# Gate products of the parallel merge as three products of rounded parts and remainders

## The chip, the cores and the metric

The kernel runs on the 8 cores of one Trainium2 chip. The time is the device time of the slowest core in microseconds (us). Every core computes 128 of the 1024 output rows. No core waits for another: each reads the sequence up to its own rows and repeats the work on keys and values that precedes them.

## The reference

The block is layer norm, a mixer with two branches that gates merge, a residual with layer norm, an expert layer (PEER), and a last residual with layer norm. What matters for this change, cut from the reference:

```python
proj = jnp.einsum('bld,dn->bln', h, w_in)            # pool, q, k, v, z, b, a, gate_pool, gate_delta
y_a = jnp.einsum('blc,cd->bld', y_pool, w_br_pool)   # pooled branch
y_b = jnp.einsum('blc,cd->bld', o, w_br_delta)       # gated delta rule branch, o * silu(z)
merged = jax.nn.sigmoid(gate_pool) * y_a + jax.nn.sigmoid(gate_delta) * y_b
return jnp.einsum('bld,de->ble', merged, w_out)
```

The gates are 2 x 1024 columns of `proj` for the core's own 128 rows: a product of a 128 x 1024 matrix with a 1024 x 2048 matrix, all in float32, followed by a sigmoid.

## The kernel before, in words

The program is a chain of six stages: the first layer norm (`embed_norm_phase`), keys and values for the whole sequence (`keys_values_phase`), the projections of the core's own rows (`own_phase`), the chunked delta rule (`delta_phase`), the merge and residual (`mix_phase`), and the experts (`experts_phase`). Each stage writes one instruction stream per engine by hand, with semaphores between them, and ends with a barrier at which all five engines arrive: the next stage starts when the last engine has come through its list. A DMA counts for its engine until it is issued, not until it has landed.

`own_phase` has two parts. First come 20 blocks (`OWN_KINDS`: 4 pool, then q and z in turn four times, 4 q, 4 z), each a product of a 1024 x 128 weight block with `hT_win`, the transposed own rows with 16 rows before them (144 columns). The weights come through a ring of 6 buffers of 512 KB, the first two of them loaded in the stage before: SyncE (SP) issues block n when block n - 6 has been multiplied. ScalarE (ACT) takes each result out of PSUM, VectorE (DVE) convolves or pools it. Beside that ACT issues 20 small stores of the diagonal inverses (`z_skewed`) in blocks 1 to 10.

Then come the gates: 8 groups of 256 columns, 8 float32 matmuls each (L840), the weights in a ring of 4 buffers of 1 MB that SP fills once the last of the 20 blocks is issued (L787). ACT applies the sigmoid of each group (L896). In front of the first four sigmoids ACT issues two DMAs each (L984, L985, `load_inverse`): the blocks `an` and `zt` of chunks 0 to 3 that the delta stage reads first. PE may start group g only when the sigmoid of group g - 2 has freed its PSUM bank (L838).

`keys_values_phase` already computes its products in the way that the change brings to the gates: ACT rounds each weight block into a float32r tile (L550), DVE subtracts it for the remainder (L622), and PE multiplies high by high, high by low and low by high parts (L535).

The function that issues the delta blocks reads 128 rows of 256 numbers with this pattern, whose outermost dimension is 2:

```python
ap=[[SKEWED // 2, 2], [PAIRS * CHUNK, CHUNK], [1, PAIRS * CHUNK]]
```

Of the kernel before, what the change touches and what calls it, by code (L numbers as in the profile page):

```python
# [738 lines left out]
def own_phase(nc, k, io):  # L739
# [11 lines left out]
    AHEAD, BUFS = len(k["w_own"]), 6  # L751
    GATE, GBUFS = 256, 4
    GATES = 2 * D // GATE
    with Phase(nc, "own") as ph:
# [3 lines left out]
        WG = [ph.sb(f"wg{u}", [P, DB, GATE]) for u in range(GBUFS)]  # L758
# [16 lines left out]
        sig = {n: ph.sem(n) for n in ("mm", "gates", "taken", "conv", "silu", "sq", "ss", "ss_read", "scaled", "pooled", "mixed", "mixed_read", "sigmoid",  # L775
# [7 lines left out]
        def _(sp):  # L783
            def load_gates(g):
                if g >= GBUFS:
                    sp.wait_ge(sig["gates"], g - GBUFS + 1)
                sp.dma_start(WG[g % GBUFS][:], io["w_gates"][g].rearrange("p (b c) -> p b c", c=GATE)).then_inc(g_in[g % GBUFS], 16)  # L787

# [10 lines left out]
            for g in range(GATES):  # L799
                load_gates(g)  # L800

# [5 lines left out]
        def _(pe):  # L807
# [27 lines left out]
            for g in range(GATES):  # L835
                pe.wait_ge(g_in[g % GBUFS], 16 * (g // GBUFS + 1))
                if g >= 2:
                    pe.wait_ge(sig["sigmoid"], g - 1)  # L838
                for b in range(DB):
                    last = nc.tensor.matmul(MG[g % 2][:, 0:GATE], k["hT_win"][:, b, LEAD:], WG[g % GBUFS][:, b, :], start=b == 0, stop=b == DB - 1)  # L840
# [3 lines left out]
        def _(act):  # L844
            exp = lambda out, x, scale=1.0: nc.scalar.activation(out, x, ACT.Exp, scale=scale)

            def silu_q(n):
# [6 lines left out]
                nc.scalar.activation(SQ[n % 2][:].rearrange("p (c t) -> p c t", t=CHUNK), q, ACT.Square).then_inc(sig["sq"], 1)  # L854

# [4 lines left out]
            for n, kind in enumerate(OWN_KINDS):  # L860
# [21 lines left out]
                if q_at(n - 2) is not None:  # L882
                    silu_q(q_at(n - 2))
            act.wait_ge(sig["ss_read"], 1)
# [5 lines left out]
            for g in range(GATES):  # L890
                if g == 0:
                    act.wait_ge(z_stored, 16 * SLOTS_16 * PAIRS)
                if g < DELTA_RING:
                    load_inverse(act, k, io, g)
                act.wait_ge(sig["gates"], g + 1)
                nc.scalar.activation(k["merge_gates"][:, g * GATE:(g + 1) * GATE], MG[g % 2][:, 0:GATE], ACT.Sigmoid).then_inc(sig["sigmoid"], 1)  # L896

        @block.vector
        def _(dve):
# [23 lines left out]

            def pool_group(g):
# [12 lines left out]
            for n, kind in enumerate(OWN_KINDS):  # L937
# [4 lines left out]
                elif kind == "q":  # L942
                    convolve(q_at(n))
            dve.wait_ge(sig["ss"], HEADS)
# [839 lines left out]
```

## Time and profile before

| | us |
|---|---|
| median of 3 runs | 1003.88 (1001.56 to 1007.12) |
| the profiled execution's own time | 1009.97 |
| its span on the slowest core, core 2 | 1008.1 |
| spans of all cores | 994.9 to 1008.1 |
| PE busy | 807.5 (80%) |
| DVE busy | 553.5 (55%) |
| ACT busy | 244.9 (24%) |
| POOL busy | 293.8 (29%) |

Times within the span are counted from the first instruction of core 2, the slowest. The busy shares are averages over six stages with different limits, so they do not say what a change in one stage is worth. The 40 slices of the page, each 25.2 us, show the stages one after the other; `own_phase` is in slices 12 to 16, the expert stage begins in slice 24:

```profile
PE   1698999999979968999988788767666757676675
PEclk9999899999978866889999988998887879787899
DMA  6272122332078630011167929999999999999995
GB/s 195 61 81 74 46 47 70 70 71 84 1 232 219 216 117 9 27 37 38 36 252 258 351 85 349 342 337 342 336 340 336 342 331 342 337 331 343 338 341 200
```

Each digit is a share in tenths; PEclk is the clock that TensorE was granted, in tenths of 2.4 GHz; the last line is what the DMA engines of the core moved.

### The profile page before, as it was taken

The page shows a single profiled execution, that of the slowest core. Times are in us where ns is not written, and L with a number is a line of the kernel's source. Part 1 is how long each engine was busy: PE and PEld are TensorE (multiplying, and loading weights), DVE is VectorE, ACT ScalarE, POOL GpSimd, SP SyncE. Part 2 cuts the span into 40 slices and gives each one's busy share as a digit, 9 for nine tenths or more (in the row PEclk, how much of TensorE's full clock was granted, in tenths as well). Part 3 has the DMA queues.
Part 4 walks back from the last instruction along what each step waited for, and adds up shares of the span by engine and source line. Part 5 has one row for each costly group of instructions (what it writes and reads, how often), then busy time and mean ns, then how long its engine had stood idle before and what let it go on. Part 6 is the DMA issues. An engine that isn't in the chain of part 4 may idle for free. (4 is left out here: it accounts for less than half of the span.)

```text
span 1008.1 us, 13554 instructions; the slowest of 8 cores (994.9 to 1008.1 us)
## 1 busy us (share of the span) xinstructions
PE 807.5 (80%) x5186; PEld 585.1 (58%) x5186; DVE 553.5 (55%) x1238; ACT 244.9 (24%) x534; POOL 293.8 (29%) x290
## 2 busy tenths in 40 slices
PE   1698999999979968999988788767666757676675
PEld 1478998999979756888873386323222323232232
DVE  5924666668833003677763263846565646554444
ACT  3534343422232201223221113311111111211111
POOL 6520021200000004577740022443333434233330
PEclk9999899999978866889999988998887879787899
DMA  6272122332078630011167929999999999999995
GB/s 195 61 81 74 46 47 70 70 71 84 1 232 219 216 117 9 27 37 38 36 252 258 351 85 349 342 337 342 336 340 336 342 331 342 337 331 343 338 341 200
DMA packets 64676, 200.64 MB, mean 199 GB/s; under 512 B 31188, under 2 KB 37844, under 8 KB 46692
## 3 DMA queue, kind: packets, MB, share of 16 engines
q0 software_dynamic: 18432, 134.23, 38.8%
q1 hardware_dynamic: 27316, 61.71, 20.3%
q10 hardware_dynamic: 18864, 3.84, 1.9%
q8 instruction: 42, 0.69, 0.3%
q14 instruction: 22, 0.18, 0.1%
HBM read 194.21 MB, written 5.55 MB: 198 GB/s over the span
## 5 line engine op out<-in xcount | busy, mean ns | idle before, releaser
L1527 PE MATMUL peer_acc<-peer_rows,peer_diag 128*128 128x512 f32 x176 | 93.6, 691 | 39.5 <-ACT peer_diag L1567 39.5
L1527 PE MATMUL peer_acc<-kT,peer_diag 128*128 128x512 f32 x168 | 88.7, 676 | 42.2 <-ACT peer_diag L1567 42.2
L1527 PE MATMUL peer_acc<-vT,peer_diag 128*128 128x512 f32 x168 | 87.7, 670 | 27.8 <-ACT peer_diag L1567 27.8
L1527 PEld LDWEIGHTS peer_acc<-peer_rows,peer_diag 128*128 128x128 f32 x176 | 38.3, 223 | 94.4 <-ACT peer_diag L1567 47.7
L1527 PEld LDWEIGHTS peer_acc<-kT,peer_diag 128*128 128x128 f32 x168 | 35.5, 218 | 93.5 <-ACT peer_diag L1567 52.1
L535 PE MATMUL kv_m<-hT_hi,kv_wh 128*128 128x348 f32 x360 | 82.2, 337 | 0.0
L1619 DVE SCALAR_TENSOR_TENSOR peer_rows<-peer_rows,h_own 128x1024 f32<-128x1024 f32 x44 | 53.2, 1224 | 51.2 <-DMA peer_rows<-in_peer_uv,peer_idx 51.0
L1527 PEld LDWEIGHTS peer_acc<-vT,peer_diag 128*128 128x128 f32 x168 | 35.3, 216 | 78.4 <-issue 42.5
L1619 DVE SCALAR_TENSOR_TENSOR vT<-vT,h_own 128x1024 f32<-128x1024 f32 x42 | 51.2, 1228 | 51.4 <-DMA vT<-in_peer_uv,peer_idx 51.3
L1489 POOL DMA_INDIRECT peer_rows<-in_peer_uv,peer_idx x44 | 50.0, 1137 | 100.8 <-PE peer_acc L1527 83.1
L1619 DVE SCALAR_TENSOR_TENSOR kT<-kT,h_own 128x1024 f32<-128x1024 f32 x42 | 51.1, 1224 | 48.0 <-DMA kT<-in_peer_uv,peer_idx 48.0
L535 PE MATMUL kv_m<-hT_lo,kv_wh 128*128 128x348 f32 x360 | 76.9, 322 | 0.0
L535 PE MATMUL kv_m<-hT_hi,kv_wl 128*128 128x348 f32 x360 | 76.7, 321 | 0.0
L1049 POOL TENSOR_TENSOR delta_m<-an,const_between 128x512 f32<-128x512 f32 x34 | 42.6, 1274 | 109.1 <-POOLq L100 107.1
L1562 ACT ACTIVATE peer_gelu<-peer_hid 128x4 f32<-128x4 f32 (+2 forms) x36 | 7.4, 206 | 273.7 <-DVE vT L1619 99.0
L1489 POOL DMA_INDIRECT vT<-in_peer_uv,peer_idx x42 | 48.9, 1165 | 70.1 <-PE peer_acc L1527 62.8
L1489 POOL DMA_INDIRECT kT<-in_peer_uv,peer_idx x42 | 45.2, 1075 | 77.9 <-PE peer_acc L1527 67.8
L631 DVE SCALAR_TENSOR_TENSOR conv<-kv_y,kv_taps,conv 128x1040 f32<-128x1040 f32 (+2 forms) x54 | 64.7, 1199 | 1.9
L535 PEld LDWEIGHTS kv_m<-hT_hi,kv_wh 128*128 128x128 f32 x360 | 60.9, 190 | 3.9 <-issue 0.4
L535 PEld LDWEIGHTS kv_m<-hT_lo,kv_wh 128*128 128x128 f32 x360 | 61.2, 190 | 0.0
L535 PEld LDWEIGHTS kv_m<-hT_hi,kv_wl 128*128 128x128 f32 x360 | 60.8, 189 | 0.0
L840 PE MATMUL own_mg<-own_wg,hT_win 128*128 128x256 f32 x128 | 38.2, 473 | 10.6 <-ACT merge_gates L896 10.6
(321 smaller groups left out, 1403.7 us busy)
## 6 DMA issues: line engine op xcount, KB each, us to landing
own_wg<-in_w_gates SPq DMA_DIRECT2D x8, 1024.0 KB, 8.9
w_kv<-in_w_kv SPq DMA_DIRECT2D x15, 512.0 KB, 4.0
own_w<-in_w_own SPq DMA_DIRECT2D x12, 512.0 KB, 5.5
kT<-in_x SPq DMA_DIRECT2D x8, 512.0 KB, 5.1
w_own<-in_w_own SPq DMA_DIRECT2D x8, 512.0 KB, 5.1
vT<-in_w_branches SPq DMA_DIRECT2D x1, 4096.0 KB, 20.3
mix_w_out<-in_w_out SPq DMA_DIRECT2D x1, 4096.0 KB
kT<-in_w_query SPq DMA_DIRECT2D x4, 1024.0 KB, 27.0
```

The costliest lines, as they stand in the source:

```text
L535: last = nc.tensor.matmul(M[u][:, c, 0:size_of(c)], w[:, b, :], k[h][:, b, BOUNDS[c]:BOUNDS[c + 1]], start=b == 0 and w is not wl and h == ...
L631: ins = stt(out=c, in0=y[:, j:j + size], scalar=taps[:, n, j:j + 1], in1=c, op0=ALU.mult, op1=ALU.add)
L840: last = nc.tensor.matmul(MG[g % 2][:, 0:GATE], k["hT_win"][:, b, LEAD:], WG[g % GBUFS][:, b, :], start=b == 0, stop=b == DB - 1)
L1049: mul = lambda out, a, b: nc.gpsimd.tensor_tensor(out, a, b, ALU.mult)
L1489: nc.gpsimd.indirect_dma_start(ROWS[s % RING], None, io["peer_uv"], bass.IndirectOffsetOnAxis(ap=IDX[:, s:s + 1], axis=0)).then_inc(rows_i ...
L1527: last = nc.tensor.matmul(ACC[:, c, :], DIAG[s % DIAGS][:], ROWS[s % RING][:, D + c * 512:D + (c + 1) * 512], start=False, stop=s == SLOTS ...
L1562: nc.scalar.activation(GEL[:, mine.start:mine.stop], HID[:, mine.start:mine.stop], ACT.Gelu).then_inc(sig["gelu"], 1)
L1619: stt(out=u, in0=u, scalar=1.0, in1=k["h1"][:], op0=ALU.mult, op1=ALU.mult, accum_out=HID[:, s:s + 1]).then_inc(sig["dot"], 1)
```

## The change

The gate products are written as three float32r products each, as in `keys_values_phase`, over 512 columns at once. The rows of h are split into `h_hi` and `h_lo` once, in block 6 and 7 of the first part. The gate weights come in 8 pieces of 1 MB: a piece is half of the 1024 input rows for 512 columns (`PARTS` = 2), so two pieces make a group, and there are four groups. For each piece ACT rounds (`gate_hi`), DVE subtracts (`gate_lo`), both into rings of 2, and PE runs 4 x 3 matmuls of 512 columns (`mm3`). The split of the first two pieces stands in blocks 14 and 18 of the first part.

The ring of weight blocks goes from 6 to 4 buffers, that of gate weights from 4 to 3. SP now issues three of the gate pieces between weight blocks, after blocks 8, 12 and 16, and frees a gate buffer after the split of its piece and no longer after its product. The eight DMAs of the delta blocks go from ACT to the end of SP's list, and the sigmoids are four, of 512 columns.

```diff
-    AHEAD, BUFS = len(k["w_own"]), 6
-    GATE, GBUFS = 256, 4
+    AHEAD, BUFS = len(k["w_own"]), 4
+    GATE, GBUFS, PARTS = 512, 3, 2
     GATES = 2 * D // GATE
+    PER = DB // PARTS
+    PIECES_G = GATES * PARTS
+    load_gates_at, split_at = {8: 0, 12: 1, 16: 2}, {14: 0, 18: 1}
...
-        WG = [ph.sb(f"wg{u}", [P, DB, GATE]) for u in range(GBUFS)]
+        WG = [ph.sb(f"wg{u}", [P, PER, GATE]) for u in range(GBUFS)]
+        GHI, GLO = ([ph.sb(f"g{n}{u}", [P, PER, GATE], F32R) for u in range(2)] for n in ("hi", "lo"))
+        h_hi, h_lo = (ph.sb(f"h_{n}", [P, DB, OWN], F32R) for n in ("hi", "lo"))
...
             def load_gates(g):
                 if g >= GBUFS:
-                    sp.wait_ge(sig["gates"], g - GBUFS + 1)
+                    sp.wait_ge(sig["g_lo"], g - GBUFS + 1)
...
             for n in range(BUFS, N):
                 sp.wait_ge(sig["mm"], n - BUFS + 1)
                 load_block(sp, k, io, "w_own", n)
-            for g in range(GATES):
+                if n in load_gates_at:
+                    load_gates(load_gates_at[n])
+            for g in range(len(load_gates_at), PIECES_G):
                 load_gates(g)
+            sp.wait_ge(z_stored, 16 * SLOTS_16 * PAIRS)
+            for c in range(DELTA_RING):
+                load_inverse(sp, k, io, c)
...
-            for g in range(GATES):
-                pe.wait_ge(g_in[g % GBUFS], 16 * (g // GBUFS + 1))
-                if g >= 2:
+            pe.wait_ge(sig["h_lo"], 1)
+            for p in range(PIECES_G):
+                g = p // PARTS
+                pe.wait_ge(sig["g_lo"], p + 1)
+                if g >= 2 and p % PARTS == 0:
                     pe.wait_ge(sig["sigmoid"], g - 1)
-                for b in range(DB):
-                    last = nc.tensor.matmul(MG[g % 2][:, 0:GATE], k["hT_win"][:, b, LEAD:], WG[g % GBUFS][:, b, :], start=b == 0, stop=b == DB - 1)
+                for i in range(PER):
+                    b = p % PARTS * PER + i
+                    last = mm3(nc, MG[g % 2][:], (h_hi[:, b, :], h_lo[:, b, :]), (GHI[p % 2][:, i, :], GLO[p % 2][:, i, :]), b == 0, b == DB - 1)
                 last.then_inc(sig["gates"], 1)
...
+            def gate_hi(p):
+                act.wait_ge(g_in[p % GBUFS], 16 * (p // GBUFS + 1))
+                if p >= 2:
+                    act.wait_ge(sig["gates"], p - 1)
+                nc.scalar.copy(GHI[p % 2][:], WG[p % GBUFS][:]).then_inc(sig["g_hi"], 1)
...
+                if n == 6:
+                    nc.scalar.copy(h_hi[:], k["hT_win"][:, :, LEAD:]).then_inc(sig["h_hi"], 1)
+                if n in split_at:
+                    gate_hi(split_at[n])
...
-            for g in range(GATES):
-                if g == 0:
-                    act.wait_ge(z_stored, 16 * SLOTS_16 * PAIRS)
-                if g < DELTA_RING:
-                    load_inverse(act, k, io, g)
-                act.wait_ge(sig["gates"], g + 1)
-                nc.scalar.activation(k["merge_gates"][:, g * GATE:(g + 1) * GATE], MG[g % 2][:, 0:GATE], ACT.Sigmoid).then_inc(sig["sigmoid"], 1)
+            for p in range(PIECES_G):
+                if p + 2 < PIECES_G:
+                    gate_hi(p + 2)
+                if p % PARTS == PARTS - 1:
+                    g = p // PARTS
+                    act.wait_ge(sig["gates"], p + 1)
+                    nc.scalar.activation(k["merge_gates"][:, g * GATE:(g + 1) * GATE], MG[g % 2][:], ACT.Sigmoid).then_inc(sig["sigmoid"], 1)
...
+            def gate_lo(p):
+                dve.wait_ge(sig["g_hi"], p + 1)
+                if p >= 2:
+                    dve.wait_ge(sig["gates"], p - 1)
+                tt(GLO[p % 2][:], WG[p % GBUFS][:], GHI[p % 2][:].bitcast(F32), ALU.subtract).then_inc(sig["g_lo"], 1)
...
+                if n == 7:
+                    dve.wait_ge(sig["h_hi"], 1)
+                    tt(h_lo[:], k["hT_win"][:, :, LEAD:], h_hi[:].bitcast(F32), ALU.subtract).then_inc(sig["h_lo"], 1)
+                if n - 1 in split_at:
+                    gate_lo(split_at[n - 1])
...
+            for p in range(2, PIECES_G):
+                gate_lo(p)
```

The order in which ACT runs the gate part before, after the last of the 20 blocks (`an` and `zt` are the delta blocks, `merge_gates` the sigmoids):

```order
L845 ACTIVATE rq<-own_lnq 128x8
L984 DMA an<-a_skewed 128x1x256
L985 DMA zt<-z_skewed 128x1x256
L896 ACT_TABLE_LOAD
L896 ACTIVATE merge_gates<-own_mg 128x256
L984 DMA an<-a_skewed 128x1x256
L985 DMA zt<-z_skewed 128x1x256
L896 ACTIVATE merge_gates<-own_mg 128x256
L984 DMA an<-a_skewed 128x1x256
L985 DMA zt<-z_skewed 128x1x256
L896 ACTIVATE merge_gates<-own_mg 128x256
```

and the same place of the changed kernel, where `own_ghi` is the rounded piece:

```order
L858 ACTIVATE rq<-own_lnq 128x8
L873 CAST own_ghi<-own_wg 128x2048 x2
L919 ACT_TABLE_LOAD
L919 ACTIVATE merge_gates<-own_mg 128x512
L873 CAST own_ghi<-own_wg 128x2048 x2
L919 ACTIVATE merge_gates<-own_mg 128x512
L873 CAST own_ghi<-own_wg 128x2048 x2
L919 ACTIVATE merge_gates<-own_mg 128x512 x2
```

The DMAs have left ACT; six of the eight casts stand there in their place, each pair ahead of a sigmoid.

SP's list from the last weight blocks to the end of the stage, before (`own_w` and `w_own` are buffers of the same ring, `own_wg` the gate weights):

```order
L365 DMA w_own<-in_w_own 128x1024 x2
L365 DMA own_w<-in_w_own 128x1024 x4
L365 DMA w_own<-in_w_own 128x1024 x2
L787 DMA own_wg<-in_w_gates 128x2048 x8
L97 UNCONDITIONAL_BRANCH
```

and in the changed kernel:

```order
L365 DMA w_own<-in_w_own 128x1024
L792 DMA own_wg<-in_w_gates 128x2048
L365 DMA w_own<-in_w_own 128x1024
L365 DMA own_w<-in_w_own 128x1024 x2
L792 DMA own_wg<-in_w_gates 128x2048 x5
L1020 DMA an<-a_skewed 128x1x256
L1021 DMA zt<-z_skewed 128x1x256
L1020 DMA an<-a_skewed 128x1x256
L1021 DMA zt<-z_skewed 128x1x256
L1020 DMA an<-a_skewed 128x1x256
L1021 DMA zt<-z_skewed 128x1x256
```

Three gate pieces now stand among the weight blocks (the last of them is shown), five behind them, and the eight DMAs of the delta blocks (six of them are shown) come last, in front of the branch to the barrier.

## Rows read from the trace of the kernel before

**Rows 1.** Spans and mean granted clock of the cores.
```profile
core 2: 1008.1 us, clock 0.897
...
core 5: 995.1 us, clock 0.904
```

**Rows 2.** Timeline of PE, gate part: start us, us, instruction, [idle before <-releaser].
```profile
337.58 12.78 PE L840 MATMUL own_mg<-own_wg,hT_win 128*128 128x256 f32 x48
355.70 6.04 PE L840 MATMUL own_mg<-own_wg,hT_win 128*128 128x256 f32 x16 [5.34 <-ACT merge_gates L896]
362.52 4.46 PE L840 MATMUL own_mg<-own_wg,hT_win 128*128 128x256 f32 x16 [0.79 <-ACT merge_gates L896]
371.41 14.96 PE L840 MATMUL own_mg<-own_wg,hT_win 128*128 128x256 f32 x48 [4.43 <-ACT merge_gates L896]
```

**Rows 3.** Timeline of ACT, gate part (ACTq is a DMA issue).
```profile
341.11 0.19 ACT L845 ACTIVATE rq<-own_lnq 128x8 f32<-128x8 f32 x1
...
344.65 10.47 ACTq L985 DMA_DIRECT2D zt<-z_skewed  x1
...
367.40 3.44 ACTq L985 DMA_DIRECT2D zt<-z_skewed  x1
...
382.21 0.39 ACT L896 ACTIVATE merge_gates<-own_mg 128x256 f32<-128x256 f32 x1 [3.82 <-PE own_mg L840]
386.41 0.38 ACT L896 ACTIVATE merge_gates<-own_mg 128x256 f32<-128x256 f32 x1 [3.81 <-PE own_mg L840]
```

**Rows 4.** Stretches: us, busy (instructions) of each engine, PEclk, DMA share, GB/s.
```profile
60.00:262.00 202.00, 194.35 (x1439) 186.53 (x1438) 128.51 (x186) 69.60 (x104) 23.95 (x26) 0.98 0.32 67
285.00:337.00 52.00, 49.69 (x340) 47.37 (x339) 15.12 (x47) 11.59 (x39) 0.00 (x0) 0.83 0.89 269
...
400.00:445.00 45.00, 44.11 (x670) 38.98 (x668) 30.49 (x72) 11.72 (x28) 25.07 (x24) 0.81 0.10 31
450.00:500.00 50.00, 48.48 (x873) 43.42 (x874) 39.02 (x94) 14.32 (x35) 36.42 (x35) 1.00 0.13 40
```

**Rows 5.** Timeline of PE in the keys and values stage.
```profile
240.45 0.64 PE L535 MATMUL kv_m<-hT_hi,kv_wl 128*128 128x348 f32 x3
240.92 0.64 PE L535 MATMUL kv_m<-hT_hi,kv_wh 128*128 128x348 f32 x3
```

**Rows 6.** Groups by line, each shape apart, of ACT and DVE.
```profile
L550 ACT CAST kv_wh<-w_kv 128x1024 fp32r<-128x1024 f32 x15 | 15.9, 1060 | 7.7 <-DMA w_kv<-in_w_kv 6.4 <-PEq L100 1.2
...
L622 DVE TENSOR_TENSOR kv_wl<-w_kv,kv_wh 128x1024 fp32r<-128x1024 f32 x15 | 18.4, 1226 | 49.6 <-ACT kv_wh L550 49.6
```

**Rows 7.** Timeline of SP in the delta stage.
```profile
427.25 0.48 SPq L984 DMA_DIRECT2D an<-a_skewed  x1
427.77 0.50 SPq L985 DMA_DIRECT2D zt<-z_skewed  x1
428.38 0.89 SPq L984 DMA_DIRECT2D an<-a_skewed  x1
429.31 3.67 SPq L985 DMA_DIRECT2D zt<-z_skewed  x1
443.27 0.48 SPq L984 DMA_DIRECT2D an<-a_skewed  x1
...
472.42 0.48 SPq L984 DMA_DIRECT2D an<-a_skewed  x1
...
486.56 0.48 SPq L984 DMA_DIRECT2D an<-a_skewed  x1
```

**Rows 8.** DMA queue of SP, 443 to 453 us: packets, MB, share of 16 engines.
```profile
q1 hardware_dynamic: 336, 0.34, 10.4%
```

**Rows 9.** Gate weights issued after 336 us, from issue to landing.
```profile
DMA to landing us min/median/max: 7.0/8.3/9.5
```

**Rows 10.** Weight blocks issued in 284 to 290 us, from issue to landing.
```profile
DMA to landing us min/median/max: 8.8/9.1/9.3
```

**Rows 11.** Timeline of PE, part of the 20 blocks.
```profile
305.05 5.02 PE L827 MATMUL own_m<-hT_win,own_w 128*128 128x144 f32 x32
...
310.36 5.02 PE L827 MATMUL own_m<-hT_win,own_w 128*128 128x144 f32 x32
```

More of the change, by code:

```diff
@@ L774, in own_phase @@
         consts_in, w_in, g_in = ph.sem("consts_in"), k["w_own_in"], ph.sems("g_in", GBUFS)
-        sig = {n: ph.sem(n) for n in ("mm", "gates", "taken", "conv", "silu", "sq", "ss", "ss_read", "scaled", "pooled", "mixed", "mixed_read", "sigmoid",
+        sig = {n: ph.sem(n) for n in ("h_hi", "h_lo", "g_hi", "g_lo", "mm", "gates", "taken", "conv", "silu", "sq", "ss", "ss_read", "scaled", "pooled", "mixed", "mixed_read", "sigmoid",
                                       "setup", "ln", "ln_half", "factors", "lnq", "q_exp", "q_factors")}
@@ L1739, in lay_out @@
     a["w_own"] = blocks(np.concatenate([w[:, c:c + P] for c in own], axis=1))
-    a["w_gates"] = blocks(w[:, g0:], 256)
+    gates = blocks(w[:, g0:], 512)
+    a["w_gates"] = gates.reshape(len(gates), P, 2, -1).transpose(0, 2, 1, 3).reshape(2 * len(gates), P, -1)
     a["w_ba"] = by_rows(w[:, b0:g0])
```

## The prediction

> **What bounds the kernel now.** I read the spans of the cores first, then the timelines of PE and ACT over the gate part, then the table of stretches, and last SP's own issues. Cores do not wait for each other, so what one stage saves on a core comes off that core's end, as long as no later stage gives it back. Core 2 ends last; core 5 ends 13 us earlier [rows 1].
>
> On core 2 the gate part runs from 337.6 us [rows 2] to the last sigmoid at 386.41 + 0.38 = 386.8 us [rows 3], 49.2 us. It holds 128 matmul records. A group of 16 takes 386.41 - 382.21 = 4.2 us when PE is fed [rows 3], so eight groups are 33.6 us. PE waits 5.34 + 0.79 + 4.43 = 10.6 us for sigmoids [rows 2]. The remaining 5.0 us are groups that run slower after the two long waits (the group that starts at 355.70 is 6.04 us long [rows 2]). The sigmoids are late because ACT is issuing the delta blocks: one issue holds it for 10.47 us, a later one for 3.44 us [rows 3]. So this part is bound by PE, and behind it by an engine that is blocked in DMA issues. Nothing else covers it.
>
> **The change part by part.** First the products. The 64 float32 matmuls of 256 columns go, with 33.6 + 5.0 us. 96 float32r matmuls of 512 columns come. No row shows such a matmul of 512 columns; of 348 columns three take 240.92 - 240.45 = 0.47 us, 157 ns each [rows 5], where the granted clock is 0.98 or more [rows 4]. By columns that is 231 ns, and at the clock of 0.81, at which the gate part's neighbours run [rows 4], 231 / 0.81 = 285 ns. That is the upper end; if the part of the 157 ns that exceeds 348 columns at 2.4 GHz (12 ns) does not grow, it is (213 + 12) / 0.81 = 278 ns, and at full clock 225 ns. I take 280 ns at 0.81: 12 x 0.28 = 3.4 us a piece, 27 us for eight.
>
> Then the splits. A cast of 1024 columns takes 1.06 us on ACT, a subtraction 1.23 us on DVE [rows 6]. A piece is 2048 columns: 2.1 and 2.45 us as upper ends, 1.8 and 2.2 if a fixed part of some 0.3 us is paid once. I take 2.1 and 2.45. With two buffers piece p can be cast only when piece p - 2 is multiplied, and multiplied only when it is cast and subtracted. Two pieces so take 3.4 + 2.1 + 2.45 + 0.1 for hand-overs = 8.0 us, 4.0 us a piece: this loop, not PE alone, sets the pace. Followed in time: piece 0 runs 337.6 to 341.0, piece 1 to 344.4. The exponentials end some 0.3 us later than at 341.3 [rows 3], since ssq waits on DVE behind the second subtraction, so piece 2 is cast from 341.6 and multiplied 346.2 to 349.6. Piece 4 is cast from 349.6 and subtracted at 354.2, pieces 4 to 7 start at 354.2, 357.6, 362.2 and 365.6, and PE ends at 369.0. With a last sigmoid of 0.6 us (twice 0.38 is the bound [rows 3]) the compute side ends at 369.6 instead of 386.8: 17.2 us less.
>
> The splits of h and of pieces 0 and 1 stand in the 20 blocks. A pair of blocks takes 310.36 - 305.05 = 5.31 us [rows 11], and in 285 to 337 us ACT is busy 11.6 and DVE 15.1 us of 52 [rows 4]. Added are 1.06 + 2 x 2.1 on ACT and 1.23 + 2 x 2.45 on DVE, each in a block of its own, and PE runs one block ahead of ACT: nothing, at worst 0.5 us each.
>
> The queue behind the gates. The sigmoids lose their DMAs, which now stand at the end of SP's list, and the barrier waits for SP. In the delta stage four such DMAs in a row are issued in 429.31 + 3.67 - 427.25 = 5.7 us, the first two in 0.5 us each, the fourth in 3.67 [rows 7]: the first fit into the queue, the next go at the pace at which it drains. SP's queue then moves 336 packets of 1 KB, 0.34 MB, in the 8 us from 444 to 452 and takes 10.4% of 16 engines [rows 8]: 43 GB/s or 128 KB in 3.0 us, on about two engines. Eight of them: 5.7 + 4 x 3.0 = 17.7 us if nothing is ahead of them. SP issues gate piece 7 when piece 4 is subtracted, 354.2, so it is at the first delta block at 354.7. Piece 7, 1 MB, is ahead in the same queue; alone it would take about 3.1 us at 340 GB/s, the rate of the page's late slices. SP then arrives at 354.7 + 17.7 + 3.1 = 375.5 us, 6 us after the last sigmoid. Lower end: the queue takes all eight at 0.5 us each, 358.7, and the sigmoid decides at 369.6. Upper end: 10.47 us for one of them and 3.0 for the six others behind the first, 354.7 + 0.5 + 10.5 + 18 = 383.7. I take 375.5, nearest to the rows in which SP itself issues them: the stage ends 386.8 - 375.5 = 11.3 us earlier.
>
> The Trainium skill gives a reason for the two engines (DMA: Bandwidth & Descriptors, Why a DMA increments its semaphore by 16 and not by 1): a DMA runs on the largest number of engines up to 16 that divides the slowest dimension of both its patterns, and here that dimension is 2. By this rule the trace agrees, with 10.4% of 16 engines; with all 16 the queue would be no term and the sum would be the 369.6.
>
> The rings. Gate weights now come one by one: piece 5 is issued at 346.2 and wanted on ACT at 353.0, 6.8 us later, where gate loads took 7.0 to 9.5 us [rows 9] with the delta blocks beside them. Pieces 6 and 7 have 8.6 and 6.8 us. Between 0 and 2.5 us each; since nothing competes now I take 0.5 us in all. The weight blocks have 4 buffers: block n is issued when block n - 4 is done and needed three blocks later, 3 x 2.65 = 7.9 us, where it was 13.3 us. Loads issued in 284 to 290 us took 8.8 to 9.3 us [rows 10]; I take 1 us for the whole ring, and 0 to 18 as bounds.
>
> Behind the stage. At clock 0.81 (400 to 445 us) two chunks of the delta rule take 443.27 - 427.25 = 16.0 us, at 1.00 (450 to 500 us) 486.56 - 472.42 = 14.1 us [rows 4, 7]. If the clock returns at the same moment as now, 11.3 us more of this stage run at 0.81, and 12% of them are lost: 1.4 us. If it returns with the work, nothing.
>
> The sum against the profiled execution: -11.3 + 0.5 + 1 + 1.4 = -8.4 us, 1009.97 to 1001.6. The median of the runs lies 6.1 us below that execution; 1003.88 - 8.4 = 995.5. I say 995.
>
> **The rivals.** (a) The compute side sets the end: SP is through before 369.6. For it speaks that the first two issues take 0.5 us; against it the fourth, 3.67 us [rows 7]. Saved are 17.2 less 12% of it (2.1) and 1.5 for the rings: 13.6, so 990. A higher clock helps this case alone: at 1.00 a piece costs 2.8 us, and the loop ends three times 0.6 us sooner, so 988. The stretch of float32r products ran at 0.98 for 202 us, the float32 ones at 0.83 [rows 4].
>
> The Trainium skill says to budget 1.95 GHz, 13/16, for dense matmuls on all cores (TensorE: Matmul & The Clock Gate, Part 1). This trace disagrees for the float32r stretch, with 0.98, and agrees for the stretches at 0.81; by the rule (a) is 990, by the float32r row 988.
>
> (b) SP's tail is as slow as the slow issues of ACT: SP arrives at 383.7, saved are 3.1 - 1.5 - 0.4 = 1.2 us, 1003. For it: the same blocks cost ACT 10.47 us once, with gate weights in the engines; against it: here only piece 7 is ahead.
>
> (c) Slower: the ring of 4 starves PE among the 20 blocks. Every one of the 16 blocks behind the first four that lands later than 7.9 us after its issue holds PE by the difference. At 9.1 us [rows 10] that is 1.2 x 16 = 19 us, more than the 9.4 us gained elsewhere: 1003.9 - 9.4 + 19 = 1013. It decides from a mean landing of 8.5 us on. For it: the stores of ACT and three pieces of 1 MB share the engines, 0.89 busy in this stretch [rows 4]. Against it: a block needs 512 KB in 2.65 us, 198 GB/s, and this stretch moved 269.
>
> (d) The products do not get cheaper: float32r of 512 columns costs more than one pass. At twice the 280 ns PE would need 54 us, and the kernel would be 10 us slower or more; rows 5 speak against it.
>
> **How the numbers follow.** The forecast has 0.50, with a range of its own of 989 to 1000; (a) 0.18, (b) 0.17, (c) 0.12, (d) 0.03. A measurement of this kernel tells 0.5%, 5 us, from no change: below 998.9 lie 0.9 of the forecast and all of (a), with a little of (b), 0.66; within 0.5% lie the rest of the forecast and most of (b), 0.21; slower (c) without its mild half, and (d), 0.13. The range 986 to 1004 leaves out (c), (d) and the best of (a), 0.18.
>
> **What would show it.** In the changed profile: the matmuls of 512 columns at 280 ns from start to start, or 225 at full clock; PE waiting for DVE before pieces 2, 4 and 6 by 1.2 to 1.8 us and not before 3, 5 and 7; SP's last `zt` issued some 6 us after the last sigmoid, with PE, ACT and DVE idle until then; no PE wait on `in_w_own` over 1 us in the 20 blocks; the clock back at 1.00 near 448 us. I am wrong if the last sigmoid and the barrier are within 1 us of each other, if PE waits for weight blocks again and again, or if the stage ends as now and the time moves elsewhere.

## The result and the profile after

| | before | after |
|---|---|---|
| median of 20 runs each, us | 1002.75 (998.54 to 1034.0) | 999.86 (995.05 to 1007.66) |
| ratio | 1 | 0.9964 (0.995 to 0.9978) |
| profiled execution: time, us | 1009.97 | 999.7 |
| its spans on the eight cores, us | 994.9 to 1008.1 | 986.2 to 998.0 |

The change saves 3.6 us (2.2 to 5.0) of 1003; 8.4 were forecast. The time is inside the range of 986 to 1004, but less than half of the gain came; a range of 18 us is wider than any gain in question, so lying in it says little. Ratios are taken over undisturbed runs alone. The page of the kernel after, the header and its 40 slices of 25.0 us each:

```profile
span 998.0 us, 13513 instructions; the slowest of 8 cores (986.2 to 998.0 us)
PE   1699999999977867999979778866667676767766
PEclk9999999999988997999989789898887988787789
```

Slices 14 and 15 hold the gates. From slice 13 to 18, which is the gate part and the first third of the delta stage, PEclk read 8 8 6 6 8 8 before and reads 8 9 9 7 9 9 now: the stretches of [rows 4] around the gates stood at 0.83 and 0.81 before, and here the gates run at 1.00 but for eight matmuls, shown below. The cores and their clocks, two of eight rows (before: [rows 1]):

```profile
core 2: 986.2 us, clock 0.926
core 5: 998.0 us, clock 0.912
```

Core 5 is now the slowest, and the rows below are its own. First the gate part, the timeline of PE (before: [rows 2]). Columns are start, duration, engine, line, instruction, and in brackets the idle time before it with its releaser; a duration is longer than the step to the next matmul, as the rows of neighbouring matmuls overlap:

```profile
341.27 0.39 PE L350 MATMUL own_mg<-own_glo,own_h_hi 128*128 128x512 f32 x1
341.49 0.39 PE L351 MATMUL own_mg<-own_ghi,own_h_lo 128*128 128x512 f32 x1
...
345.90 0.50 PE L349 MATMUL own_mg<-own_ghi,own_h_hi 128*128 128x512 f32 x1 [2.66 <-DVE own_glo L951]
...
348.67 0.63 PE L351 MATMUL own_mg<-own_ghi,own_h_lo 128*128 128x512 f32 x1
349.10 0.63 PE L349 MATMUL own_mg<-own_ghi,own_h_hi 128*128 128x512 f32 x1
...
354.90 0.50 PE L349 MATMUL own_mg<-own_ghi,own_h_hi 128*128 128x512 f32 x1 [1.65 <-DVE own_glo L951]
362.31 0.50 PE L349 MATMUL own_mg<-own_ghi,own_h_hi 128*128 128x512 f32 x1 [1.66 <-DVE own_glo L951]
```

The gate part begins at 337.50 us. PE waits for the subtraction ahead of pieces 2, 4 and 6 and of no other. A matmul of 512 columns takes 0.22 to 0.23 us from start to start. About 1 us after the longest wait, from 346.96 us on, the step is 0.43 us for eight matmuls (348.67 to 349.10 is one of them), and then 0.23 again; the granted clock from 345.9 to 352 us is 0.72.

The last sigmoid, from ACT's timeline (before: [rows 3]), and SP's tail behind the gates:

```profile
368.14 0.60 ACT L919 ACTIVATE merge_gates<-own_mg 128x512 f32<-128x512 f32 x1 [5.01 <-PE own_mg L351]
```

```profile
339.72 15.48 SPq L792 DMA_DIRECT2D own_wg<-in_w_gates  x4
355.25 0.58 SPq L1020 DMA_DIRECT2D an<-a_skewed  x1
355.87 0.56 SPq L1021 DMA_DIRECT2D zt<-z_skewed  x1
356.47 3.92 SPq L1020 DMA_DIRECT2D an<-a_skewed  x1
...
371.94 2.85 SPq L1021 DMA_DIRECT2D zt<-z_skewed  x1
```

The sigmoids end at 368.14 + 0.60 = 368.7 us and SP at 371.94 + 2.85 = 374.8 us: 6.1 us in which only SP issues and PE, ACT, DVE and POOL do nothing. The delta stage starts at 376.0.

What the forecast did not have stands ahead of the gates. ACT's timeline and, under it, PE's, among the 20 blocks:

```profile
298.17 6.43 ACTq L882 DMA_DIRECT2D z_skewed<-z_blocks  x1
298.38 1.03 ACT L904 CAST own_h_hi<-hT_win 128x1024 fp32r<-128x1024 f32 x1
304.64 3.82 ACTq L882 DMA_DIRECT2D z_skewed<-z_blocks  x1
308.50 0.28 ACT L891 ACTIVATE z<-own_m 128x128 f32<-128x128 f32 x1 [9.10 <-issue]
```

```profile
299.81 2.00 PE L837 MATMUL own_m<-hT_win,w_own 128*128 128x144 f32 x15
308.93 3.46 PE L837 MATMUL own_m<-hT_win,w_own 128*128 128x144 f32 x13 [7.12 <-ACT z L891]
```

ACT is held for 6.43 and 3.82 us by the issue of two small stores, `z_skewed`, and PE for 7.12 us by ACT, since its result bank is not taken out. SP's timeline shows what had been issued just before:

```profile
293.40 0.54 SPq L792 DMA_DIRECT2D own_wg<-in_w_gates  x1
...
302.21 0.55 SPq L792 DMA_DIRECT2D own_wg<-in_w_gates  x1
```

The first two early gate pieces of 1 MB each went out at 293.40 and 302.21 us, and ACT's blocked issues run from 298.17 to 308.5, so the second piece went out while ACT was already held. In the profile before, all waits of PE in this part came to 0 to 2.6 us a core; here they are 4.2 to 8.7 us. The clocks differ in this comparison, 0.81 on all cores before and 0.77 to 0.99 now (300 to 320 us); cores of the same clock are compared further down.

**Stages.** The means over cores, in us, worked out from the first and last rows of each stage: "20 blocks" to the first gate matmul, "gates" from there to the last sigmoid's start, "tail" from there to the first matmul of the delta stage. The clock column is the granted clock in the first part of the delta stage (400 to 440 us), which splits the cores into two kinds (see the experiments).

| profile, cores | clock | 20 blocks | gates | tail | delta | mix | experts |
|---|---|---|---|---|---|---|---|
| before, 8 | 0.81 | 56.2 | 46.0 | 1.3 | 145.1 | 48.0 | 428.0 |
| before again, 6 | 0.81 | 56.2 | 45.7 | 1.3 | 145.2 | 48.4 | 427.6 |
| before again, 2 | 1.00 | 52.5 | 45.1 | 1.3 | 138.4 | 48.3 | 427.5 |
| after, 8 | 1.00 | 56.7 | 30.4 | 8.1 | 140.1 | 48.4 | 431.9 |
| after again, 6 | 1.00 | 53.9 | 30.8 | 7.9 | 139.7 | 48.5 | 427.7 |
| after again, 2 | 0.81 | 57.7 | 30.2 | 7.5 | 146.5 | 47.1 | 428.0 |
| after timed, 8 | 0.81 | 57.5 | 30.3 | 6.7 | 147.0 | 48.0 | 429.1 |

### The profile page after: what moved, and what is told of

The parts are those of the page before. It is cut to its first block and busy times, and to the rows that moved or that the text cites. A ratio compares the mean times of both kernels' runs of the same rounds, so it can differ in the third digit from the quotient of the medians.

```text
span 998.0 us, 13513 instructions; the slowest of 8 cores (986.2 to 998.0 us)
## 1 busy us (share of the span) xinstructions
PE 786.5 (79%) x5154; PEld 563.5 (56%) x5154; DVE 571.4 (57%) x1247; ACT 259.9 (26%) x539; POOL 281.4 (28%) x290
## 5 line engine op out<-in xcount | busy, mean ns | idle before, releaser
L1525 POOL DMA_INDIRECT peer_rows<-in_peer_uv,peer_idx x44 | 46.0, 1046 | 102.2 <-PE peer_acc L1563 84.2
L1525 POOL DMA_INDIRECT vT<-in_peer_uv,peer_idx x42 | 45.0, 1072 | 80.5 <-PE peer_acc L1563 72.4
L1603 ACT ACTIVATE peer_diag<-const_ident,peer_act 128x128 f32<-128x128 f32 x128 | 41.9, 391 | 16.8 <-DVE peer_act L1664 10.5
```

The source lines that it names most:

```text
L1525: nc.gpsimd.indirect_dma_start(ROWS[s % RING], None, io["peer_uv"], bass.IndirectOffsetOnAxis(ap=IDX[:, s:s + 1], axis=0)).then_inc(rows_i ...
L1603: nc.scalar.activation(DIAG[s % DIAGS][:], k["ident"][:], ACT.Copy, scale=ACTV[:, s:s + 1]).then_inc(sig["diag"], 1)
```

## The experiments

Theory A, formed from the rows above: the gates and the tail behave as forecast, and the missing gain is lost among the 20 blocks, where the early gate pieces stand in the DMA engines ahead of ACT's stores. Rival B: it is the ring of 4 weight buffers. Rival C: the rows were read at clock 0.81, and at another clock the gain is smaller. Besides, the three-product form itself was separated from the move of the delta loads. The runs were made on three chips, each with its own runs of the kernel before: `before_again`, `after_again`, `late_gates` and `wide_loads` on one (median before 1005.52 us); `both`, `spread_wide`, `before_sp_delta` and `before_early_gates` on the next (1006.65); `after_timed`, `before_ring4`, `sp_delta_wide` and `plain_ring4` on the third (1006.25).

**The two kernels once more** (`before_again`, `after_again`, unchanged).

The two expectations use the letters A and B for two theories of the clock, not for theory A and rival B above.

> The kernel before, unchanged, profiled once more, to see whether the granted clock of 0.81 from 290 to 445 us belongs to it or to that one execution. Theory A (the clock differs from execution to execution): the 20 blocks now run at 1.00, take about 48 to 50 us instead of 53.6 to 57.3, the delta stage about 140 instead of 145, and the span is near 1000 us, not 1008. Theory B (the float32 gate products and blocks bring the clock down, the changed kernel keeps it up): 0.81 again, and the same stage times as in the first profile.

> The changed kernel, unchanged, profiled once more. Both theories expect the gate part at 30.6 us and some 7.8 us from the last sigmoid to the delta stage, and PE held among the 20 blocks by ACT's stores behind an early gate piece. Theory A expects that the clock of the 20 blocks may now be 0.81 on some cores, with the delta stage then 3 to 5 us longer; theory B expects 1.00 again.

Measured: 1002.27 and 993.26 us, one run each. The clock turned out to belong to a pair of neighbouring cores and to an execution, not to a kernel. Three cores of the kernel before:

```profile
core 5: 999.2 us, clock 0.894
core 6: 983.5 us, clock 0.920
core 7: 989.6 us, clock 0.913
```

and two stretches of the delta stage (columns as in [rows 4]) on core 1 of the kernel before, then on its core 6:

```profile
400.00:445.00 45.00, 44.84 (x693) 40.35 (x692) 31.34 (x73) 11.29 (x29) 27.66 (x26) 0.81 0.11 35
450.00:500.00 50.00, 48.48 (x866) 43.41 (x865) 38.66 (x94) 15.59 (x36) 37.04 (x34) 1.00 0.28 103
```

```profile
400.00:445.00 45.00, 43.47 (x772) 38.89 (x770) 34.97 (x87) 12.64 (x32) 35.26 (x33) 1.00 0.13 40
```

So both theories of the clock are half right: the level is no property of the kernel, and it does not belong to a whole execution either. The same kernel in the same execution has cores at 0.81 and cores at 1.00 in this stretch, and the second kind ends about 11 us earlier (mean spans 997.6 and 986.5 us). Between the kernels, cores of a kind compared: at 0.81 997.6 to 988.5, 9.1 us less; at 1.00 986.5 to 981.9, 4.6 us less. Two cores stand behind one mean of each kernel, so a difference of 1 or 2 us in these is not told. The direction of rival C is seen, and in the stages it shows in gates + tail: 47.0 to 37.7 (9.3 us) at 0.81, 46.4 to 38.7 (7.7 us) at 1.00.

The 0.81 core of the kernel after shows the forecast's own case, PE's timeline of core 1:

```profile
332.07 0.43 PE L349 MATMUL own_mg<-own_ghi,own_h_hi 128*128 128x512 f32 x1
332.34 0.43 PE L350 MATMUL own_mg<-own_glo,own_h_hi 128*128 128x512 f32 x1
...
339.18 0.55 PE L349 MATMUL own_mg<-own_ghi,own_h_hi 128*128 128x512 f32 x1 [1.42 <-DVE own_glo L951]
...
346.99 0.55 PE L349 MATMUL own_mg<-own_ghi,own_h_hi 128*128 128x512 f32 x1 [1.23 <-DVE own_glo L951]
```

A matmul step is 0.26 us, and two pieces take 346.99 - 339.18 = 7.8 us.

**Later gate pieces** (`late_gates`).

```diff
-    load_gates_at, split_at = {8: 0, 12: 1, 16: 2}, {14: 0, 18: 1}
+    load_gates_at, split_at = {14: 0, 16: 1, 18: 2}, {16: 0, 18: 1}
```

> The changed kernel with the first three gate pieces loaded behind weight blocks 14, 16 and 18 instead of 8, 12 and 16, that is, behind the last of ACT's stores, and piece 0 split in block 16 instead of 14. If the early gate pieces hold ACT's stores in the queue, and by them PE for 7 us (queue theory), the 20 blocks shrink from 54.3 to 59.0 us to about 48 to 50, and the ratio to the kernel before is 0.988 to 0.991 instead of 0.9964. If the four-buffer ring of weight blocks is the cause (ring theory), the 20 blocks stay at 54 us or more, since more pieces then compete with the last blocks, and the ratio stays within 0.995 to 0.998.

Measured: ratio 0.9937 (0.9898 to 0.9975), less than was expected. ACT's timeline on core 5, at the place where it was held before:

```profile
295.31 0.28 ACT L891 ACTIVATE z<-own_m 128x128 f32<-128x128 f32 x1 [1.13 <-PE own_m L837]
295.32 2.05 ACTq L882 DMA_DIRECT2D z_skewed<-z_blocks  x2
```

ACT waits for PE again and not PE for ACT: the store issues fall from 20 to 25 us a core to 9.3 to 11.9, and none is over 2.1 us. What is left of PE's waits, 3.6 to 5.6 us, ends with a weight block's DMA and stands behind the new place of the pieces:

```profile
308.62 2.23 PE L837 MATMUL own_m<-hT_win,own_w 128*128 128x144 f32 x16 [1.98 <-DMA own_w<-in_w_own]
```

The 20 blocks take 51.7 us (mean of 8 cores, all at 1.00 in 300 to 320 us) instead of 56.7 in the profile after and 53.9 at 1.00 in the second one. So theory A holds for the stage. For the whole time this run alone does not tell: its interval covers that of the kernel after (0.9906 to 0.9974 in `after_timed` below).

**The early pieces alone, in the kernel before** (`before_early_gates`): three of its gate weights are issued among the weight blocks, nothing else is changed.

```diff
+                if n in (10, 14, 18):
+                    load_gates((n - 10) // 4)
-            for g in range(GATES):
+            for g in range(3, GATES):
```

> The kernel before with another part alone: three of its eight gate loads (1 MB each, same size as the new pieces) are issued among the weight blocks, behind blocks 10, 14 and 18, which with six buffers is when blocks 4, 8 and 12 are multiplied, as in the changed kernel. Queue theory: the issues of ACT's 20 stores take 20 to 23 us in sum instead of 16 to 18, the longest 5 to 7 us instead of 3 to 5, and PE waits 4 to 8 us for ACT among the 20 blocks instead of 0 to 4. Ring theory (only four buffers together with the pieces do harm): the waits stay at 0 to 4 us.

Measured: one run, 1007.09 us. The 20 blocks take 61.2 us on the four 0.81 cores and 59.2 on the others, against 56.2 and 52.5 in `before_again`. The first rows are ACT's timeline on core 3, the row after them PE's:

```profile
287.26 10.68 ACTq L865 DMA_DIRECT2D z_skewed<-z_blocks  x2
297.99 0.28 ACT L872 COPY own_yq<-own_m 128x144 f32<-128x144 f32 x1 [10.36 <-issue]
```

```profile
298.68 0.77 PE L822 MATMUL own_mixed<-own_pooled,own_pool_w 128*128 128x128 f32 x2 [7.31 <-ACT y_pool L883]
```

The first of the three gate loads went out at 289.58 us, 2.3 us after the issue of 10.68 us had begun, so weight blocks held its beginning. What tells are the sums: nothing but the place of three loads was changed, the 20 store issues come to 20 to 30 us a core where the ring of 6 has 10 to 20 without these loads, and PE waits for ACT for 2.7 to 11.3 us a core (0 to 3.1 in `before_again` at 0.81, 3.4 and 4.1 on its 1.00 cores). This shows the mechanism with the old products and the ring of 6: with 1 MB loads in the engines ACT's store issues are held longer.

**The ring of 4 alone** (`before_ring4`).

```diff
-    AHEAD, BUFS = len(k["w_own"]), 6
+    AHEAD, BUFS = len(k["w_own"]), 4
```

> The kernel before with 4 instead of 6 buffers for the weight blocks, nothing else. By my prediction a shallower ring can only cost (1 us). But in late_gates and spread_wide the issues of ACT's stores took 8 to 12 us in sum, against 16 to 18 before, so the shallower ring may be what keeps SP's queue short in the first blocks. If so: sum of store issues 8 to 12 us here too, PE waits for ACT 0 to 1 us, and the 20 blocks 47 to 50 us at clock 1.00 and 53 to 54 at 0.81. If the three gate loads behind the stores did it: 16 to 18 us and 51 to 58 as before.

Measured: one run, 1011.84 us, all cores at 0.81. The 20 blocks take 53.9 us, 2.3 less than before (at the same clock, on another chip), PE waits 0 to 0.5 us in them, and the store issues come to 8.4 us on all cores but one. ACT's timeline on core 2:

```profile
301.58 0.85 ACTq L863 DMA_DIRECT2D z_skewed<-z_blocks  x2
```

Rival B falls at this clock, and with its sign turned: with fewer weight blocks on their way a pair of stores is issued in 0.85 us, and nothing waits. At 1.00 the ring of 4 was not run alone; in `spread_wide` below its two 1.00 cores wait 1.7 and 2.4 us for weight blocks. The time of this run is high for another reason. Its mix stage took 54.5 us on every core, 48 elsewhere, at this clock (core 2):

```profile
524.00:580.00 56.00, 47.80 (x106) 21.57 (x107) 14.25 (x24) 5.18 (x9) 0.39 (x1) 0.78 0.86 281
```

The same long mix stage appears in `before_sp_delta` on cores 0 and 1 alone (54.5, clock 0.79 where its core 4 has 0.93), in `wide_loads` on cores 6 and 7 alone (54) and in `plain_ring4` on cores 2 and 3 alone (53): a pair's clock, not the ring.

**Delta loads in more pieces** (`wide_loads`): each block of 128 rows is loaded by two DMAs of 64 rows, whose pattern has 64 outermost instead of 2.

```diff
+def half_of(t, c, e):
+    return bass.AP(tensor=t.tensor, offset=c * SKEWED + e * (SKEWED // 2), ap=[[PAIRS * CHUNK, CHUNK], [1, PAIRS * CHUNK]])
...
-    sp.dma_start(k["AN"][q][:], whole(io["a_skewed"], c)).then_inc(k["a_in"][q], 16)
+    for t, to, done in (("AN", "a_skewed", "a_in"), ("ZT", "z_skewed", "z_in")):
+        for e in range(2):
+            sp.dma_start(k[t][q][e * CHUNK:(e + 1) * CHUNK, :], half_of(io[to], c, e)).then_inc(k[done][q], 16)
```

> The changed kernel with each delta block loaded as two DMAs of 64 rows, whose outermost dimension is 64 instead of 2, so twice as many DMAs of half the size. If the pattern with the outermost 2 is what makes the tail (it runs on about two engines, 43 GB/s), SP is through before the last sigmoid, the 7.8 us from it to the delta stage shrink to 1.3, and the ratio falls by 0.006 to 0.990. If the tail is the cost of issuing alone, 16 issues of 0.5 us behind gate piece 7 end at the same time as the last sigmoid or up to 3 us behind it, ratio 0.990 to 0.993. If what the stage gains is given back later (experts bound by transfers), the ratio stays at 0.996.

Measured: ratio 0.9888 (0.9841 to 0.9934). SP's timeline on core 5:

```profile
348.73 1.08 SPq L1027 DMA_DIRECT2D an<-a_skewed  x2
...
358.23 1.21 SPq L1027 DMA_DIRECT2D zt<-z_skewed  x2
```

A pair is now issued in 1.2 us for the same 128 KB, and SP is through at 359.4, ahead of the last sigmoid at 362.8. The tail goes from 7.8 to 1.5 us on all cores, and the delta stage gives little of it back (140.8 at 1.00 and 146.8 at 0.81, where `after_again` has 139.7 and 146.5). The Trainium skill's rule on the number of engines that a DMA runs on (DMA: Bandwidth & Descriptors, Why a DMA increments its semaphore by 16 and not by 1) agrees with this trial. In the tail of the kernel after (369 to 374.8 us on core 5) the 16 DMA engines are busy for 0.14 of their time at 44 GB/s, about two engines' worth; here, from 355 to 359.4 us, for 0.33 at 91 GB/s, the worth of five, so more than two have worked. The number of DMAs was doubled together with the outermost dimension, and the two were not tried apart.

**Both** (`both`: the two edits above), **and the pieces further apart** (`spread_wide`: wide loads with `{13: 0, 17: 1}, {16: 0, 18: 1}`, so only two pieces stand among the blocks).

> The changed kernel with the late gate pieces (behind blocks 14, 16 and 18) and the split delta loads together. Late pieces alone took PE's waits for ACT out of the 20 blocks (5.4 us on average to 0) and put 4.5 us of waits for weight blocks in their place; split loads alone took 6 us off the tail. If the two effects are independent, a core ends 6 us earlier than with late pieces alone (971 to 975 us at the high clock instead of 979) and the ratio is 0.985 to 0.988. If what the stage gains is given back later, in the delta or the expert stage, the ratio stays at 0.989 to 0.994.

> The changed kernel with split delta loads and only two gate pieces among the weight blocks, behind blocks 13 and 17, the third behind the last block. If PE's waits for weight blocks in late_gates came from three pieces of 1 MB within 6 blocks, they fall from 4.5 us to about 1 to 2 and the 20 blocks take 48 to 49 us at a clock of 1.00; ratio 0.982 to 0.986, the best of all. If the ring of 4 buffers alone is too shallow, they stay at 3 us or more. The third piece is wanted 4 us into the gate part and issued 9 us ahead of it: no wait for it is expected by either.

Measured, on one chip: 0.9839 (0.9795 to 0.9883) and 0.9793 (0.9726 to 0.9859), medians 993.26 and 988.11 us where the kernel before had 1006.65. The 20 blocks of `both` take 51.7 us at 1.00. In `spread_wide` PE waits 0 to 0.3 us in them on the six 0.81 cores, they take 53 to 54 us there, and its core 5 has a span of 986.0 us at a mean clock of 0.898, its core 6 one of 973.8 at 0.924.

These two have the lowest ratios of the study, and `spread_wide` beats the kernel before by 2.1%. Between the two the intervals overlap.

**The move of the delta loads alone** (`before_sp_delta`): the kernel before, with `load_inverse` taken from in front of the sigmoids to the end of SP's list; products, rings and loads of weights as they were.

```diff
+            sp.wait_ge(z_stored, 16 * SLOTS_16 * PAIRS)
+            for c in range(DELTA_RING):
+                load_inverse(sp, k, io, c)
...
-                if g == 0:
-                    act.wait_ge(z_stored, 16 * SLOTS_16 * PAIRS)
-                if g < DELTA_RING:
-                    load_inverse(act, k, io, g)
```

> The kernel before with one part of the change alone: the eight delta DMAs go from ACT to the end of SP's list. The sigmoids are no longer late, so PE's 10 us of waits in the gate part go, and with them the groups at the lower clock (5 us); but SP stands for 17.7 us or more behind its last gate load, which waits for group 3. By my reading the last sigmoid comes at 34 to 35 us instead of 45 (0.81), SP issues the last gate load at 17 us and is through at 17 + 17.7 + 3 = 38: the stage ends 8 us earlier, as much as in the changed kernel, ratio 0.991 to 0.994. Rival: the gain is in the products, then the stage keeps 42 us or more and the ratio is 0.997 to 1.000.

Measured: 1000.04 us, median of 6 runs (992.37 to 1027.59), too scattered for a ratio. The profile is clear. PE's timeline of the float32 gates, on core 5:

```profile
334.71 17.43 PE L843 MATMUL own_mg<-own_wg,hT_win 128*128 128x256 f32 x80
360.40 1.08 PE L1096 MATMUL delta_bx<-const_ident,kT 128*128 128x128 f32 x4 [8.26 <-PEq L100]
```

The old products run without a wait, 16 in 3.45 us at 1.00: the gates take 27.8 us there and 33.8 at 0.81, the tail 7.4 and 4.5. Gates and tail together come to 35.2 and 38.3 us. With the new products they come to 38.7 and 37.7, and in the kernel before to 46.4 and 47.0 (`after_again` and `before_again`, another chip). So nearly all that the change brings to the gate part comes from ACT being rid of the delta loads; at 1.00 the three-product form is 3 us slower than the float32 products without their waits.

**The same at a time that can be compared** (`after_timed`, unchanged; `sp_delta_wide`: `before_sp_delta` with the wide loads; `plain_ring4`: that with the ring of 4).

> The changed kernel, unchanged, timed beside the kernel before on this chip. Its ratio elsewhere was 0.9964 with all cores but a few at the high clock, while here, by two profiles, cores of either clock are met. If the small gain came from a chip that granted the changed kernel's cores the high clock, at which the stall among the 20 blocks costs most, the ratio here is 0.990 to 0.994. If the change is worth only 3 to 4 us at any clock, it is 0.995 to 0.998.

> The kernel before, float32 gate products, with the delta DMAs on SP and split in two. It stands against both and spread_wide, which have the same tail but the three-product gates. If the products in three parts are worth something beside the moved DMAs, this kernel is slower than both (ratio 0.984) by their part: at 0.81 33.8 against 30.4 us of gates, 3 us, ratio 0.987 to 0.990. At clock 1.00 it has 27.8 against 30.4, so where most cores are at the high clock it is the faster one, 0.981 to 0.985.

> As sp_delta_wide, with 4 buffers for the weight blocks. If the shallower ring keeps ACT's stores from waiting in the queue, the 20 blocks shrink by 3 to 4 us against sp_delta_wide and the ratio is 0.978 to 0.984, as good as spread_wide (0.979) without any of the three-product gates. If not, it equals sp_delta_wide or is 1 us worse.

Measured, on one chip and nearly all cores at 0.81: 0.994 (0.9906 to 0.9974), 0.9901 (0.9861 to 0.9941), 0.9877 (0.9803 to 0.9952). The first of them says that the unchanged kernel saves 6.0 us (2.6 to 9.5) on this chip, where the first comparison had 3.6 (2.2 to 5.0). With old products and wide loads, gates and tail take 33.8 + 1.3 = 35.1 us; with new ones and wide loads 30.2 + 1.5 = 31.7. Once the tail is gone the new products are worth 3.4 us by the stages at 0.81, and cost 3.0 us at 1.00 (30.6 + 1.5 against 27.8 + 1.3, the last from `before_sp_delta`'s gates with this tail). `plain_ring4` has the 20 blocks at 54.0 us instead of 55.2, less than the expected gain, and its time is not told from that of `sp_delta_wide`.

## Why the prediction was right or wrong

Two terms of the sum failed: "the stage ends 11.3 us earlier", which is 1.5 to 3.1 us too large, and "the rings ... I take 1 us", where the mechanism that costs most was not looked for and which measures 1.3 to 4.2 us. The rest of what is missing is in stages that the change does not touch.

**Products: right.** At 0.81 a matmul takes 0.26 us from start to start, 0.28 forecast; at 1.00 0.23, 0.225 forecast. PE waits ahead of pieces 2, 4 and 6 by 1.2 to 1.4 us at 0.81 and 1.65 at 1.00, and the loop of two pieces takes 7.8 us, 8.0 forecast. The casts took 1.9 us and the subtractions 2.29 (2.1 and 2.45 taken), as these groups by line show:

```profile
L951 DVE TENSOR_TENSOR own_glo<-own_wg,own_ghi 128x2048 fp32r<-128x2048 f32 x7 | 16.0, 2291 | 15.5 <-ACT own_ghi L873 15.5
L873 ACT CAST own_ghi<-own_wg 128x2048 fp32r<-128x2048 f32 x7 | 13.2, 1899 | 7.3 <-PE own_mg L351 7.3
```

The last sigmoid ended at 368.7, 369.6 forecast. That agreement is in part luck: core 5 runs at 1.00, where the four pieces on the path (2, 4, 6 and 7) take 2.8 us instead of 3.4, and the wait of 2.66 us and the eight matmuls at half pace cost it. Gates last 30.2 us at 0.81 and 30.8 at 1.00.

**SP's tail: right.** SP was through at 374.8, 375.5 forecast; two issues of 0.6 us, one of 3.9, then 2.8 to 2.9 us each (3.0 forecast). Rivals (a) and (b) fall by this row. Rival (d) falls by the matmul rows.

**"The stage ends 11.3 us earlier": the first step that failed.** Where the stage ends now was forecast well; where it ended before was overstated. The start was core 2 of one execution, whose gates and tail took 50.1 us. The mean of the eight cores in the same profile is 47.3, and the spread is 46 to 50: the slowest core of an execution is the slowest partly by chance, and its stall is not what the change removes on average. By the means of the first pair the gain of gates and tail is 8.9 us (47.3 to 38.4). By those of the second pair the gain of gates and tail is 9.3 us at 0.81 and 7.7 at 1.00, with the 0.5 us for late gate pieces already in it; 11.3 - 0.5 = 10.8 were forecast.

**"The rings ... I take 1 us": the second step that failed.** It looked for the cost at the weight blocks and there is little: waits for `w_own` are 0 to 1.4 us a core in the profile after. The ring of 4 costs nothing at 0.81 and speeds the stores (`before_ring4`), so rival (c) had its sign wrong there. But the early gate pieces, priced only against the weight blocks, hold ACT's 20 stores, and ACT holds PE: waits of 4.2 to 8.7 us a core. Not all of them are new. At 0.81 all waits of PE in the 20 blocks are 0 to 3.1 us in the two profiles before and 1.3 to 5.0 in `after_again` and `after_timed`; at 1.00 they are 3.4 and 4.4 before and 4.2 to 6.5 in `after_again`. In stage times the 20 blocks grew by 1.4 us at 1.00 and 1.5 at 0.81 between the second pair of profiles and by 1.3 us in `after_timed`. In the first profile of the kernel after they are 4.2 us above the 1.00 cores of `before_again`; there the clock fell to 0.83 in 300 to 320 us on core 5 while PE was waiting, where `late_gates` had 1.00. The growth stays smaller than the waits since some waits were there before, and since at 0.81 the ring of 4 gives back 1 to 2 us (2.3 in `before_ring4`, 1.2 in `plain_ring4`). The row that should have warned was [rows 3]: a 10.47 us issue on ACT with loads of gate weights in the engines. The prediction used it for SP's tail and not for ACT's stores.

**The delta stage: right on the 0.81 cores.** It grew by 1.3 us at 0.81 in the second pair (1.9 in `after_timed`), 1.4 forecast, and the reason given, "the clock returns at the same moment as now", is what the profiles show. On 62 of the 64 cores at 0.81, in 12 profiles, the granted clock, read in windows of 2 us, is back at 1.00 between 442 and 452 us (on the other two at 468 us), whether the stage began at 356 or at 388 us. The kernel before is in [rows 4], its core 2 begins the stage at 387.7 us; core 2 of `spread_wide` begins it at 356.3:

```profile
400.00:440.00 40.00, 39.89 (x622) 35.90 (x617) 27.73 (x66) 10.54 (x26) 26.56 (x25) 0.81 0.11 31
450.00:500.00 50.00, 45.19 (x784) 39.59 (x779) 35.19 (x86) 13.55 (x32) 28.73 (x28) 1.00 0.40 139
```

At 1.00 the stage grew by 1.3 us as well, which this reason cannot explain. A part has a cause that the profiles show: behind the tail of 7.9 us PE begins the stage at a granted clock of 0.50 (core 5 of `after_again`, 364 to 367 us), where behind the old tail of 1.3 us it begins at 1.00 (core 6 of `before_again`, 371.1 to 374.1), and its first products take 4.7 us to the first `delta_t` product instead of 4.3. The rest is open, with two cores behind the mean before.

**The sum again.** With measured terms: at 0.81 -9.3 + 1.5 + 1.3 = -6.5 us, at 1.00 -7.7 + 1.4 + 1.3 = -5.0 us, and with the 4.2 us of the first profile -2.2. The measured -3.6 us (2.2 to 5.0) lies among these, and so do the 6.0 us of `after_timed`, whose cores stood at 0.81. The first pair of profiles, taken by itself, does not compare like with like: its cores gained 7.5 us in the mean, -8.9 in gates and tail, +0.6 in the 20 blocks, -5.1 in the delta stage, where all cores before stood at 0.81 and all after at 1.00, +0.4 in the mix stage, and +1.7 ahead of the 20 blocks and +3.9 in the experts, which the change does not touch.

In the first profile of the kernel after the experts took 431.9 us, the means of all other profiles are 425.5 to 429.4. That stage is bound by transfers, as a stretch of core 5 of it shows, with the same stretch of work on core 3 of the second profile under it:

```profile
690.00:810.00 120.00, 82.74 (x159) 33.70 (x157) 66.32 (x174) 19.28 (x53) 43.95 (x40) 0.86 0.99 335
```

```profile
680.00:800.00 120.00, 82.54 (x156) 34.05 (x157) 66.38 (x173) 20.49 (x57) 44.82 (x40) 0.84 1.00 339
```

The DMA engines are full in both, at 335 and 339 GB/s; 1% of 430 us is the 4 us. Why they moved less there is not shown, and the change touches nothing in that stage. It was not one execution's chance: in the 20 runs of the kernel after, 153 of 160 cores have a mean granted clock of 0.908 or more, as the cores of its profile have, and their mean span is 991.4 us, where the 1.00 cores of `after_again` have 981.9. For the 20 runs of the kernel before the clocks and spans of the cores are not on record. So how much of the shortfall belongs to the clock, to the waits and to the untouched stages is bounded by the sums above and not settled.

## What to carry to other kernels

An issue of a DMA can hold its engine as long as an engine's work, so a load that is issued earlier has to be priced against every engine that issues transfers in that stretch, the small stores too, and not only against the loads whose place it takes. Take a stage's cost from the mean over cores and over the clocks that occur; the slowest core of one execution overstated its own stalls here, 50.1 us against a mean of 47.3. And try each part of a change alone: here the gain came from moving loads off ACT, while the new products, the larger part of the code, brought 3 us at one clock and cost 3 at the other, by the stage times.

## What the runs showed of the hardware

- TensorE's granted clock in a stage differs between pairs of neighbouring cores and between executions of one kernel. In the first part of the delta stage it is 0.81 or 1.00, worth 7 us there; in the mix stage about 0.79 or 0.93, worth 6 us. On the 0.81 cores it came back to 1.00 at 442 to 452 us from the span's start, whatever the kernel, on all but two of 64. It fell to half for eight matmuls behind PE's wait of 2.66 us at 1.00 (the step went from 0.23 to 0.43 us), and not behind waits of 1.65 us; on the 0.81 core shown the steps stayed at 0.26 to 0.27 us but for the first behind each wait.
- A store of `z_skewed` is issued by ACT in 0.4 us in nearly all cases when the ring of weight blocks has 4 buffers and no gate load is under way (20 stores in 8.4 us in `before_ring4`). It holds ACT for up to 5.8 us with 6 buffers (`before_sp_delta`), and with 1 MB gate loads under way for 6.4 us (`after`) and, two together, for 10.7 us (`before_early_gates`). Fewer loads under way cost PE 0 to 0.5 us at 0.81, as the blocks still landed in time.
- 128 KB were issued in 2.85 us as one DMA with 2 outermost and in 1.2 us as two DMAs with 64 outermost.
